# Wider filler products in the first and the last batch of a recurrent mixer's solve

### Which function is being tuned?

```python
def rwkv7_scan(r, w, k, v, kk, a, state0):
    def step(S, inp):
        r_t, w_t, k_t, v_t, kk_t, a_t = inp
        sa = jnp.einsum('bhvk,bhk->bhv', S, -kk_t)
        S = (S * w_t[:, :, None, :] + sa[..., None] * (kk_t * a_t)[:, :, None, :]
             + v_t[..., None] * k_t[:, :, None, :])
        return S, jnp.einsum('bhvk,bhk->bhv', S, r_t)
    xs = tuple(jnp.moveaxis(t, 1, 0) for t in (r, w, k, v, kk, a))
    S, ys = lax.scan(step, state0, xs)
    return jnp.moveaxis(ys, 0, 1), S
```

### What does the change do?

At each slot of the first and the last batch, `idle` issues one product with 512 moving columns (the constant `mask_f`, zeros and ones) over the whole bank, where it issued two with 128 columns each (the constant `ones`). Weights (`ident`), waits and slots are the same.

```diff
                     _, _, engine, count = items[nxt - 2]
                     pe.wait_ge(sem(f"rw_item_{engine}"), count)
                     for _ in range(n):
-                        nc.tensor.matmul(bank[nxt % 2][:, 0:P], ident, ones, start=True, stop=True)
+                        nc.tensor.matmul(bank[nxt % 2][:, :], ident, const("mask_f"), start=True, stop=True)
...
                 if it in (0, NB - 1) and slot < 9:
-                    idle(2, items_until(it, slot))
+                    idle(1, items_until(it, slot))
```

### What did one profiled run look like?

One profiled execution on the slowest core, in us unless ns is written; L12 is line 12 of the kernel. 1 busy time (PEld: TensorE's weight loads), 2 busy tenths in 40 slices (PEclk: granted clock), 3 DMA queues, 4 the chain that ended last, 5 costly groups with the idle time before them and its releaser, 6 DMA issues.

```text
span 1572.1 us, 47715 instructions
## 1 busy us (share of the span) xinstructions
PE 1452.9 (92%) x21746; PEld 1119.6 (71%) x21746; DVE 629.4 (40%) x990; ACT 243.1 (15%) x515; POOL 114.0 (7%) x180
## 2 busy tenths in 40 slices
PE   4699999999999999999999997887989989989986
PEld 2224477556866478999996444577989989989973
DVE  5785566556039754566732306500000000001025
ACT  2101000000014553221200003110001000100102
POOL 0002222222000012112100000000000000000000
PEclk9699999999999997899987999999999999999988
DMA  9997999999230010000021941459999999999941
GB/s 365 364 397 270 380 352 364 346 368 325 81 135 1 1 59 2 3 4 4 4 96 41 365 155 42 173 206 371 422 422 420 421 421 419 423 422 422 420 181 53
DMA packets 102427, 382.00 MB, mean 243 GB/s; under 512 B 13250, under 2 KB 46273, under 8 KB 75313
## 3 DMA queue, kind: packets, MB, share of 16 engines
q1 hardware_dynamic: 83714, 313.25, 50.8%
q0 software_dynamic: 18432, 67.12, 11.6%
q10 hardware_dynamic: 176, 0.05, 0.0%
HBM read 378.26 MB, written 2.13 MB: 242 GB/s over the span
## 4 chain that ended last, share of the span: by engine, by line
PE 80%; DMA 10%; DVE 5%; issue 3%; ACT 1%; SPq 0%; DVEq 0%; ACTq 0%
PE bank L1626 19%; PE bank L1837 12%; PE bank L2180 12%; DMA arena<-in_exp_w_dram 9%; PE bank L2211 9%; PE bank L2042 7%; PE bank L1628 4%; PE bank L2155 2%; PE bank L2235 2%; PE bank L1602 1%; PE bank L1765 1%; PE bank L1710 1%; PE bank L1730 1%; PE bank L1807 1%; PE bank L1984 1%
## 5 line engine op out<-in xcount | busy, mean ns | idle before, releaser
L2180 PE MATMUL bank<-arena 128*64 128x80 f32 x8192 | 303.5, 235 | 35.0 <-DMA arena<-in_exp_w_dram 27.0
L2180 PEld LDWEIGHTS bank<-arena 128*64 128x64 f32 x8192 | 297.6, 139 | 38.7 <-issue 37.7
L1626 PE MATMUL bank<-arena 128*128 128x512 f32 (+2 forms) x928 | 305.9, 489 | 1.3 <-DVE arena L1045 1.3
L1626 PEld LDWEIGHTS bank<-arena 128*128 128x128 f32 (+1 forms) x928 | 174.6, 190 | 131.0 <-issue 116.6
L1837 PE MATMUL bank<-arena 64*64 64x32 f32 (+2 forms) x5952 | 210.2, 231 | 7.8 <-DVE arena L1344 2.6
L1837 PEld LDWEIGHTS bank<-arena 64*64 64x64 f32 x5952 | 203.9, 146 | 18.8 <-issue 9.0
L1057 DVE SCALAR_TENSOR_TENSOR arena<-arena 128x1024 f32<-128x1024 f32 x128 | 163.6, 1285 | 101.9 <-DMA arena<-in_mod_w_dram 101.8
L1523 DVE TENSOR_TENSOR arena<-arena,bank 128x160 f32<-128x160 f32 x32 | 10.3, 321 | 431.2 <-ACT arena L988 431.2
L2211 PE MATMUL bank<-arena 128*64 128x80 f32 x4096 | 145.7, 233 | 4.3 <-issue 4.3
L2211 PEld LDWEIGHTS bank<-arena 128*64 128x64 f32 x4096 | 143.6, 137 | 4.9 <-issue 4.9
L2042 PE MATMUL bank<-arena 128*128 128x512 f32 x256 | 111.9, 595 | 0.0
(11 more groups left out here) (318 smaller groups left out, 1100.6 us busy)
## 6 DMA issues: line engine op xcount, KB each, us to landing
arena<-in_exp_w_dram SPq DMA_DIRECT2D x192, 1024.0 KB, 10.2
arena<-in_mod_w_dram POOLq DMA_DIRECT2D x128, 512.0 KB, 6.4
arena<-in_mod_w_dram SPq DMA_DIRECT2D x32, 1024.0 KB, 9.7
arena<-in_w_in_dram SPq DMA_DIRECT2D x12, 2048.0 KB, 17.6
arena<-in_w_out_dram SPq DMA_DIRECT2D x12, 768.0 KB, 7.4
arena<-in_w_in_dram SPq DMA_DIRECT2D x6, 1024.0 KB, 9.0
arena<-parked_rows SPq DMA_DIRECT2D x1, 4096.0 KB, 14.7
arena<-in_w_out_dram SPq DMA_DIRECT2D x4, 1024.0 KB, 4.8
```

The source lines that it names most:

```text
L1626: return nc.tensor.matmul(bank[n % 8][0:w, 0:t1 - t0], wring[g % 3][:, k, j:j + w], xT[:, k, t0:t1], start=(k == 0), stop=(k == KT - 1), s ...
L2180: last = nc.tensor.matmul(bank[2 * (f // 2) + w][q, (f % 2) * WIN:(f % 2 + 1) * WIN], ering[(2 * (k // 4) + w) % 6][:, k % 4, f * P:(f + 1 ...
```

### What were the times without the change?

| | us |
|---|---|
| time, median of 3 runs | 1565.77 (1564.87 to 1574.06) |
| the profiled execution: its own time | 1573.75 |
| the profiled execution: its span | 1572.1 |
| TensorE busy | 1452.9 (92%) |
| VectorE busy | 629.4 (40%) |
| ScalarE busy | 243.1 (15%) |
| GpSimd busy | 114.0 (7%) |
| mean granted TensorE clock (1 is full speed) | 0.949 |

### What did the forecast say?

TensorE at its low clock was taken to bound the first and last batch. Full clock in both would save 26 us (1540 us); less some 3 us of waits a batch and half the last batch's gain, about 18: 1548 us, range 1534 to 1574.

### Did it help?

The kernel now needs 0.68% less time.

| | before | after |
|---|---|---|
| time, median (lowest to highest), 6 executions each | 1565.19 us (1561.60 to 1574.06) | 1552.59 us (1551.95 to 1554.45) |
| profiled execution: its own time | 1573.75 us | 1553.35 us |
| profiled execution: its span | 1572.1 us | 1551.4 us |
| mean granted clock of the profiled execution | 0.949 | 0.968 |

The ratio is 0.9932 with a 95% interval of 0.9903 to 0.9961: about 0.7% faster, which lies within 1%. The two medians are 12.6 us apart, but the two profiled executions 20.7 us of span. The difference between these two numbers is part of the finding: the times before are spread over 12 us, and those after over 2.5 us.

What follows compares the result with a forecast made beforehand.

Steps and rivals of the forecast that it cites:

- Both batches are bounded by TensorE at its low clock: First and last batch: TensorE bounds both slow stretches, about 609.8 to 644 us and 814.6 to 845.4 us.
- The fall follows a stretch with waits, and the wider filler keeps the clock: Both batches: the clock falls after waits (7.32 of 9.00 us busy); doubled filler columns should keep it or return it earlier.
- Half of the weight loads help too: Fillers of both batches: twice the columns with half of the weight loads should keep the clock, or bring it back earlier.
- The price: Fillers on the chain, clock unchanged: nine in slow stretches at 0.85 us, seven at full clock at 0.36: 10 us more.
- At full clock the slow work takes half the time: Slow stretches at full clock, filler aside: 13.7 us in the first batch and 14.1 us in the last.
- VectorE's steps will show as waits: First and last batch: VectorE's steps between the products will appear as waits, some 3 us a batch.
- The last batch will still fall, and rise earlier: Last batch: a fall after a wait the filler doesn't cover (3.37 of 5.00 us busy), an earlier rise, half the gain.
- The sum: Both stretches at full clock give 26 us less, 1540 us; after waits and half the last batch's gain, about 18 us.
- The gain read in the profiled execution, taken from the median time: Whole kernel: slow stretches of 34.2 and 30.8 us, read from the profile, gave the 18 us gain and 1548 us.
- The other side: Both batches: clock falls at the same places, rises no earlier, fillers cost 10 us: 1576 us; slower by over 1%: 0.02.

### Why was the prediction right in its direction and mostly in its size, and where it wasn't?

The main cause: with fillers of 512 streamed columns in place of 256, TensorE's clock stayed at 2.4 GHz through two batches that it had run in part at 1.2 GHz, where their small products take 1.7 times as long (3.56 us against 2.06 us for 64 records). In the first batch it is the fillers ahead of one wait for VectorE that do it; they shorten TensorE's idle time there from 1.18 to 0.35 us. The prediction was 1548 us, in 1534 to 1574; the measured time is 1552.59 us, with 1565.19 before and a ratio of 0.9932 (0.9903 to 0.9961). Forecast was a gain of about 18 us, measured were 12.6 us between the medians, 0.7%. The likeliest outcome named was faster by over 1% (0.56); what came is the other one, within 1% (0.42).

- *Both batches are bounded by TensorE at its low clock.* Right. In the profiled execution before, the clock was 0.50 from 612 to 644 us with TensorE busy for all of 32.00 us, and after the change it was 1.00; the first batch went from 45.3 to 33.7 us of the chain, the last one from 44.9 to 32.9 us.
- *The fall follows a stretch with waits, and the wider filler keeps the clock.* Right. With the wide filler in only the first three slots of the first batch, where TensorE waits for VectorE, the clock was 1.00 throughout (1554.2 us, last batch wide too). With it in all slots but these, the clock fell at the same wait, for some 10 us (1557.3 us). In the eight traces of this study the clock held through the first batch in the four where this wait was 0.28 to 0.35 us, and fell in the four where it was 1.17 to 1.20 us. The Trainium skill, "TensorE: Matmul & The Clock Gate", section "HAM oscillation — how this bites in real kernels", blames waits between groups of matmuls for such falls, in its example waits for DMA of about 3 to 5 us. The traces agree on the kind of place, but here the fall came at a wait of 1.18 us, behind narrow fillers, and the measurement decides. A single wait of this length isn't enough: one of 1.34 us stands about 5 us of work ahead of it in every trace, also in those that held, and with the wide filler in the first three slots alone a wait of 1.39 us came at the end of the batch, behind narrow fillers, and the clock held. Whether the shorter wait or the longer streaming ahead of it keeps the clock isn't separated.
- *Half of the weight loads help too.* Not seen. The argument named the doubled columns together with the halved loads. One product of 256 columns, with half the loads and no more columns, left the first batch's slow stretch in its trace and took 1561.3 us; four products of 128, with twice the loads of before and the 512 columns, took 1552.7 us and had none.
- *The price: 0.36 us more for a filler at full clock, 0.85 us at the low one; seven on the chain at full clock, nine at the low one.* Nearly right: 1.05 us against 0.64 is 0.41 us more, and 2.00 against 1.15 is 0.85. But only five stand on the chain of before at full clock; two of the first batch run beside VectorE and cost nothing.
- *At full clock the slow work takes half the time.* Too much: the small products took 2.06 us against 3.56, a factor of 0.58. For the 27.3 us of the first batch's slow stretch that aren't filler this makes, as an estimate, 15.8 us and not 13.7.
- *VectorE's steps will show as waits, some 3 us a batch.* Missed as a cost. In the first batch 3.6 us of the chain now lie with VectorE, but TensorE idled for 0.56 us of them, and over the batch 2.3 us where it had idled 2.5. In the last batch a new 1.2 us of the chain lie outside TensorE, and a wait of 1.54 us became one of 0.32.
- *The last batch will still fall, and rise earlier: half the gain.* This step missed. The clock stayed at 1.00, and the batch went from 44.9 to 32.9 us in the profiled pair, 12.0 us and not about 7. In the trace after, TensorE's wait at the place of the fall was 0.32 us and not 1.54, for a reason that the profile doesn't show. But with the wide filler in the last batch alone the wait was 1.34 us, and the clock stayed at 1.00 there too.
- *The sum: 26 us if both stretches ran at full clock, less the waits and half the last batch's gain, leaves 18.* It doesn't come out of its terms: 26 less 2 x 3, less half of 13.7, is about 13 us, so 1553 us. That the measured median is 1552.6 us is luck, as the terms behind it missed.
- *The gain read in the profiled execution, taken from the median time.* This is the step that failed in size. The profiled execution of before took 1573.75 us, 8 us above the median of 1565.77, and both its slow stretches were of full length (34 and 31 us); without them the two batches took 23.5 us less. Others have less of them. In 19 executions of the kernel before on one chip, the mean clock and the time go together, from 0.954 with 1570.75 us to 0.968 with 1548.16 us, and five took 1548 to 1553 us, as long as a kernel that holds the clock. The middle one of these mean clocks is 0.959, where those of the change are 0.968 to 0.970; a difference of 0.010 over 1564 us makes, as an estimate, some 31 us at the low clock of 0.50, about half of the 65 us of the profiled execution, and half of 23.5 us is close to the measured 12.6. With the last batch's fillers left as before, its slow stretch was 3.4 us long in one trace, and 31 us in another.
- *The other side: nothing changes in the clock and the fillers cost 10 us, 1576 us.* It didn't come. Where the wide filler was left out of the first three slots alone, the clock fell and was back after two wide fillers, in one trace; that this was their doing isn't shown, as in the last batch of before two products of 512 columns met the low clock, and nearly 7 us of small products behind them still ran at it.

Between the batches the first one carries more: the wide filler there alone gave 1552.6 us, in the last batch alone 1560.6, both on one chip with 1565.6 before. The two don't add up to more than the first alone (1552.6 us for both, too). The times of both together are less spread, 1551.95 to 1554.45 us in 6 executions against 1550.41 to 1559.36 in 10 with the first alone, which would fit a last batch that falls for long in some executions only; the one trace with the wide filler in the first batch alone shows a short fall. What decides whether one execution of an unchanged kernel falls, and for how long, stays open.

### What carries over to other kernels?

Look at the granted clock of each stretch beside TensorE's busy share: small products at half clock look like an engine that is 100% busy. Where short waits stand among products that stream few columns, put long fillers ahead of the waits, where they cost little: three of sixteen places did the first batch's part of the work here, and two of the three were free. Wide fillers in the other places of that batch weren't needed once the clock had held. And where a gain hangs on such a fall, compare many executions before pricing it: one profile shows one of its lengths.

### What did the runs show of the hardware that was not expected?

- The same binary loses a different amount of the clock from execution to execution: 44 executions of the kernel before on two chips took 1548.16 to 1574.88 us, with mean granted clocks of 0.949 to 0.968. Two traces of the last batch with the same products, of kernels that differ in the first batch's filler, show how much: the clock was back after 3.4 us in one and after 31 us in the other.
- The same stretch of small products with 2 x 128 columns of filler a slot, almost without gaps and some 17 us of work at full clock, ran at 0.50 where the clock had fallen ahead of it (3.56 us for 64 records, low for 34 us), and at 1.00 where it hadn't (2.06 us): it didn't bring the clock back until its end, and it didn't lose it.
- Four 128-column products with a weight load each took 1.09 us at full clock, one of 512 columns 1.05 us: the additional weight loads are nearly hidden. One of 256 columns took as long as two of 128 (0.70 and 0.71 us by the timelines).
